# Input projection of the gated convolution by seven half-block products per block, with modulation chunks in twos and a reordered seam

## What was changed

Two output tiles (a unit) are now one 2 x 2 block product: the K dimension and the tokens are cut in half, and seven products of half blocks (8 k-tiles x 3 matmuls x 288 columns) take the place of eight. The first stage makes two tiles (c, v of block 0) instead of three; the other 62 are 31 units. The token-side combinations are made once, in the place of `x_residual` and `tiles`. The weight-side sums are made per unit by DVE, and DVE also makes `w_lo` in this stage, where POOL now only waits. Block a22 is loaded twice per unit. The results are put together by ACT copies and DVE adds. Modulation chunks go in twos after the products 1 and 5 of a unit, through two buffers. The gated halves are stored to DRAM (`y_park`) and loaded back into `tiles` before the output projection, and `x` is loaded again.

```diff
@@ SP, the loads of a unit
+            def unit_loads(m, u):
+                unit = 2 * m + u
+                load_mod(m, 4 * u + 2)
+                load_mod(m, 4 * u + 3)
+                sp.wait_ge(part_sums, summed(unit, 2))
+                load_part(unit + 1, 3, RS1[:, :], a21_landed)
+                sp.wait_ge(part_sums, summed(unit, 4))
+                load_part(unit + 1, 0, RA11, raw_landed[0])
+                sp.wait_ge(w_lo_ready, operand(m, u, 4).at(1))
+                load_part(unit + 1, 2, RA21[:, :], a21_landed)
+                sp.wait_ge(w_lo_ready, operand(m, u, 5).at(1))
+                load_part(unit + 1, 1, RA12, raw_landed[1])
+                load_mod(m, 4 * u + 4)
+                load_mod(m, 4 * u + 5)
+                sp.wait_ge(w_lo_ready, operand(m, u, 6).at(1))
+                load_part(unit + 1, 3, RA22[:, :], a22_landed)
@@ SP, the seam
+            load_w(Chunk(W_COUT))
+            load_w(Chunk(W_COUT + 1))
+            park_y(m)
+            sp.wait_ge(y_parked, 32 * KT)
+            sp.dma_start(B1[:, 12 * T:], y_park[:, 12 * T:]).then_inc(x_landed[3], 16)
+            sp.wait_ge(w_used, W_COUT)
+            sp.dma_start(X[:, :], x_in).then_inc(x1_back, 16)
@@ POOL
-            with pool.Fori(W_THREE // 2, W_END // 2) as i:
-                rest(Chunk(0, 2, i))
-                rest(Chunk(1, 2, i))
+            pool.wait_ge(w_lo_ready, W_COUT)
+            with pool.Fori(0, (W_END - W_COUT) // 2) as i:
+                rest(Chunk(W_COUT, 2, i))
+                rest(Chunk(W_COUT + 1, 2, i))
@@ PE
+            def product(c, hi, lo, bank, first, last):
+                pe.wait_ge(w_hi_ready, c.at(1))
+                for k in range(HK):
+                    for x in (hi, lo):
+                        pe.matmul(PS[:, bank, 0:HALF], WH[:, c.slot, k * P:(k + 1) * P], x(k),
+                                  start=(first and k == 0 and x is hi), stop=False, skip_group_check=True)
+                pe.wait_ge(w_lo_ready, c.at(1))
+                for k in range(HK):
+                    done = pe.matmul(PS[:, bank, 0:HALF], WL[:, c.slot, k * P:(k + 1) * P], hi(k),
+                                     start=False, stop=(last and k == HK - 1), skip_group_check=True)
+                done.then_inc(w_used, 1)
+            def unit(m, u, mods):
+                n = 2 * m + u
+                a, b, c = (0, 1, 2) if u else (3, 4, 5)
...
+                product(operand(m, u, 0), *B11, a, True, False)
+                modulation(0)
...
+                product(operand(m, u, 1), *T_1, c, True, False)
+                modulation(1)
...
+                product(operand(m, u, 2), *T_2, b, True, False)
+                modulation(2)
+                pe.wait_ge(part_copied, copied_to(n, "p1"))
+                product(operand(m, u, 3), *B21, a, False, True)
+                modulation(3)
+                pe.wait_ge(part_evac, evacuated(n, "u2"))
...
+                product(operand(m, u, 4), *T_3, b, False, False)
+                modulation(4)
+                pe.wait_ge(part_copied, copied_to(n, "p5"))
+                product(operand(m, u, 5), *B22, c, False, True)
+                modulation(5)
+                pe.wait_ge(part_evac, evacuated(n, "u3"))
...
+                product(operand(m, u, 6), *T_4, b, False, True)
+                modulation(6)
-            with pe.Fori(1, KT) as m:
-                n = Chunk(W_CONV - 8, 8, m)
...
-                tile(n, 0)
...
-                ada_half(0, ADA_RING, ada_landed, m * 2 + (ADA0 + 1), 6)
...
-                tile(n + 2, 1)
...
-                tile(n + 4, 0)
-                ada_half(1, ADA_RING, ada_landed, m * 2 + (ADA0 + 2), 6)
...
-                tile(n + 6, 1)
+            def conv_units(m):
+                unit(m, 0, [(), (0, 1), (), (), (), (2, 3), ()])
+                unit(m, 1, [(), (4, 5), (), (), (), (6, 7), ()])
@@ DVE, one unit (ACT rounds the seven operands in the same order, by round_part)
+            def unit(m, u, consume, last=False, first=False):
...
+                part_lo(operand(m, u, 1), RS1[:, :])
...
+                part_sum(RA21[:, :], RA11, RA21[:, :], ALU.subtract, (raw_landed[0], n * 16 + (PART_TURNS + 16)), (part_sums, summed(n, 1)))
+                part_sum(RA11, RS1[:, :], RA11, ALU.subtract, (part_sums, summed(n, 3)), (w_lo_ready, operand(m, u, 1).at(1)))
+                part_lo(operand(m, u, 2), RA11)
+                consume(1)
+                part_lo(operand(m, u, 3), RA12)
+                part_sum(RA12, RA12, RA11, ALU.subtract, (part_sums, summed(n, 2)), (w_lo_ready, operand(m, u, 3).at(1)))
...
+                consume(2)
+                dve.wait_ge(w_used, operand(m, u, 2).at(1))
+                dve.wait_ge(part_copied, copied_to(n, "p1"))
...
+                dve.tensor_tensor(C12[v][:, :], PS[:, b, 0:HALF], P1[v][:, :], ALU.add).then_inc(part_evac, 1)
+                part_lo(operand(m, u, 4), RA21[:, :])
...
+                consume(3)
+                part_lo(operand(m, u, 5), RA12)
+                consume(4)
+                dve.wait_ge(w_used, operand(m, u, 4).at(1))
+                dve.tensor_tensor(C22[v][:, :], PS[:, b, 0:HALF], P1[v][:, :], ALU.add).then_inc(part_evac, 1)
+                part_lo(operand(m, u, 6), RA22[:, :])
+                dve.wait_ge(part_evac, evacuated(n, "u3"))
+                dve.wait_ge(part_copied, copied_to(n, "p5"))
+                dve.tensor_tensor(C22[v][:, :], C22[v][:, :], P5[v][:, :], ALU.add).then_inc(part_evac, 1)
+                dve.wait_ge(w_used, operand(m, u, 5).at(1))
+                dve.tensor_tensor(C12[v][:, :], PS[:, c, 0:HALF], C12[v][:, :], ALU.add).then_inc(part_evac, 1)
+                if not last:
+                    part_lo(operand(m, u, 7), RA11)
+                    part_sum(RS1[:, :], RA21[:, :], RS1[:, :], ALU.add, (a21_landed, n * 32 + (A21_TURNS + 64)), (part_sums, summed(n, 4)))
+                dve.wait_ge(w_used, operand(m, u, 6).at(1))
+                dve.tensor_tensor(C21[v][:, :], PS[:, b, 0:HALF], P1[v][:, :], ALU.add).then_inc(part_evac, 1)
+                dve.wait_ge(part_evac, evacuated(n, "c21"))
+            def part_lo(c, raw):
+                dve.wait_ge(w_hi_ready, c.at(1))
+                dve.tensor_tensor(WL[:, c.slot, :], raw, WH[:, c.slot, :].bitcast(F32), ALU.subtract).then_inc(w_lo_ready, 1)
@@ DVE, the seam
             def project_out(hi_done, ready, s, layer):
                 for t in range(KT):
+                    if t == 6 and not layer:
+                        dve.wait_ge(x_landed[3], 32)
                     rest(t, hi_done, t + 1, ready)
```

More of the change, by code:

```diff
@@ L50 @@
 CH3 = 2 * 3 * P
+CH2 = 2 * 2 * P
+HK = KT // 2
+PROD = 7
+UNITS = 2 * KT - 1
+RING = 6
+FIRST8 = 40
 NM = NB + 1
@@ L58 @@
 W_THREE = KT // 2
-W_CONV = W_THREE + 2
-W_COUT = W_CONV + 8 * (KT - 1)
+W_PRE = KT // 2
+W_COUT = W_PRE + PROD * UNITS
+S_COUT = W_PRE + 4 * UNITS
+PART_TURNS = 16 * (W_PRE // 2)
+A21_TURNS = 16 * (FIRST8 // 8)
 W_KV = W_COUT + KT * 2
@@ L196, in build, with piece @@
         PRS = at("probs_sample", to, [P, PAST + NS])
+        RA21 = at("a21", to, [P, CH])
+        RA11, RA12 = WR[:, 0, :], WR[:, 1, :]
+        ZS = [at(f"silu_z{a}", ro + a * HALF, [P, HALF]) for a in range(2)]
+        def piece(name, k, low):
+            return at(name, po + low * KT * T + k * T + HALF, [P, HALF])
+        P1, P5, C12, C22, C21 = ([piece(f"{n}_{u}", k, u == "v") for u in "vu"]
+                                 for k, n in enumerate(("p1", "p5", "c12", "c22", "c21")))
+        Y = [piece(f"y{a}", 6 + a, 1) for a in range(2)]
+        ADA6 = [ADA_RING[:, j, :] for j in range(2)] + [ADA_FIRST[:, j, :] for j in range(4)] + [RA22, RS1]
+        ring_slot = [c % 8 if c < FIRST8 else (c - FIRST8) % RING for c in range(8 * ADA0)]
+        ring_turn = [ring_slot[:c + 1].count(ring_slot[c]) for c in range(8 * ADA0)]
         RS = [R0, R1]
@@ L218, in halves, with wait, summed, copied_to @@
             return ap.rearrange("p (a n) -> p a n", a=2)
+        def wait(eng, s, value):
+            if not isinstance(value, int) or value > 0:
+                eng.wait_ge(s, value)
+        def summed(n, which):
+            return n * 4 + (1, 3, 2, 4)[which - 1]
+        def copied_to(n, which):
+            return n * 2 + {"p1": 1, "p5": 2}[which]
+        def evacuated(n, which):
+            return n * 5 + {"u2": 1, "u3": 2, "c22": 3, "c12": 4, "c21": 5}[which]
+        def operand(m, u, idx):
+            c = W_PRE + PROD * u + idx
+            return Chunk(c + 2 * PROD * m) if isinstance(m, int) else Chunk(c, 2 * PROD, m)
         def toks(ap):
@@ L318, in conv_loads @@
[L318 to L325, removed]
-            with sp.Fori(1, KT - 1) as m:
-                conv_loads(m, Chunk(W_CONV - 8 + 2, 8, m), False)
-            conv_loads(KT - 1, Chunk(W_COUT - 8 + 2), True)
+            sp.dma_start(PTB[:, :], ptab).then_inc(tables_landed, 16)
@@ new lines, in load_part @@
+            def load_part(unit, part, dst, landed):
```

(235 more changed lines are left out.)

227 lines of the change are left out of this document (134 added, 93 removed).

## The computation

```python
def short_conv_mixer(h, conv_buf, w_in, w_conv, w_out):
    b_g, c_g, v, z = jnp.split(h @ w_in, 4, axis=-1)
    u = c_g * v
    padded = jnp.concatenate([conv_buf.astype(u.dtype), u], axis=1)
    t = h.shape[1]
    conv = w_conv[0] * padded[:, 0:t]
    for k in range(1, CONV_WIDTH):
        conv = conv + w_conv[k] * padded[:, k:k + t]
    y = b_g * conv * jax.nn.silu(z)
    return y @ w_out, padded[:, -(CONV_WIDTH - 1):]
# h = rms_norm(x) * (1 + scale) + shift; x + gate * rms_norm(y @ w_out) goes on to the attention layer,
# with scale, shift, gate from silu(c) @ w_ada, whose columns are the "modulation" stream
```

## Where the time went without the edit

| what | value |
|---|---|
| median of 3 runs | 2300.88 us (2300.33 to 2301.13) |
| profiled execution: its own time, its span | 2301.85 us, 2300.0 us |
| PE busy over the span | 2185.6 us (95%), granted clock 0.975 |
| DVE, ACT, POOL busy over the span | 640.5, 595.8, 665.5 us |
| 400 to 600 us: PE, DVE, ACT, POOL busy | 200.00, 33.69, 34.34, 71.05 us, granted clock 1.00, 147 GB/s |
| 0 to 115 us: PE busy, DMA share | 89.92 us, 0.98 at 387 GB/s |

### One profiled run, no edit

The page is one execution under the profiler, slowest core; times in us unless marked ns, Lnnn a source line. Parts: engine busy times, 40 slices in busy tenths (PEclk is TensorE's granted clock), DMA queues, the critical chain, the costliest instruction groups (busy, mean ns, idle before and its releaser), DMA issues.

```text
span 2300.0 us, 42537 instructions
## 1 busy us (share of the span) xinstructions
PE 2185.6 (95%) x17216; PEld 2036.7 (89%) x17216; DVE 640.5 (28%) x1162; ACT 595.8 (26%) x880; POOL 665.5 (29%) x285
## 2 busy tenths in 40 slices
PE   7899999999999999999989799998899989999995
PEld 5799999999999999999989799998688865569995
DVE  3412211111111111232236811005433442222224
ACT  3121111111111111132224523332443431112221
POOL 0123333333333333333323233332222100003332
PEclk9999999999999999999989899999999999999997
DMA  9944444444444444322212222225223257752223
GB/s 370 405 189 148 146 146 146 146 146 151 160 158 159 152 159 155 113 83 82 82 64 84 118 77 80 82 82 169 84 72 91 91 164 224 236 165 74 82 82 100
DMA packets 99524, 317.30 MB, mean 138 GB/s; under 512 B 10962, under 2 KB 11090, under 8 KB 98706
## 3 DMA queue, kind: packets, MB, share of 16 engines
q1 hardware_dynamic: 98322, 314.25, 39.4%
q0 software_dynamic: 1152, 2.36, 0.6%
HBM read 301.46 MB, written 15.11 MB: 138 GB/s over the span
## 4 chain that ended last, share of the span: by engine, by line
issue 58%; PE 25%; POOL 12%; SPq 2%; DVE 2%; DMA 1%; POOLq 1%; ACT 0%; DVEq 0%; ACTq 0%
POOL w_lo L452 12%; PE ps L488 6%; PE ps L495 3%; PE ps L674 2%; PE ps L689 2%; PE ps L803 2%; PE ps L705 2%; PE ps L834 2%; PE ps L762 2%; SPq L385 1%; SPq L388 1%; PE ps L750 1%; PE ps L868 1%; PE ps L718 1%; DVE tiles L1553 0%
## 5 line engine op out<-in xcount | busy, mean ns | idle before, releaser
L452 POOL TENSOR_TENSOR w_lo<-w_raw,w_hi 128x1024 fp32r<-128x1024 f32 (+1 forms) x273 | 658.2, 2411 | 1602.3 <-ACT w_hi L883 1602.2
L488 PE MATMUL ps<-operand_hi,w_hi 128*128 128x288 f32 x3680 | 1001.0, 300 | 23.8 <-DVE operand_lo L1185 18.9
L488 PE MATMUL ps<-operand_lo,w_hi 128*128 128x288 f32 x3680 | 996.3, 297 | 0.0
L488 PEld LDWEIGHTS ps<-operand_hi,w_hi 128*128 128x128 f32 x3680 | 695.7, 189 | 33.1 <-issue 23.8
L488 PEld LDWEIGHTS ps<-operand_lo,w_hi 128*128 128x128 f32 x3680 | 694.8, 189 | 0.1
L883 ACT ACTIVATE w_hi<-w_raw 128x1024 fp32r<-128x1024 f32 (+1 forms) x273 | 287.7, 1054 | 1247.0 <-PE ps L495 761.4
L495 PE MATMUL ps<-operand_hi,w_lo 128*128 128x288 f32 x3680 | 525.6, 295 | 0.0
L495 PEld LDWEIGHTS ps<-operand_hi,w_lo 128*128 128x128 f32 x3680 | 501.1, 188 | 0.0
L1265 DVE TENSOR_TENSOR acc<-acc,tmp 128x576 f32<-128x576 f32 x32 | 77.8, 2430 | 303.8 <-ACT tmp L949 303.8
L1130 DVE TENSOR_SCALAR u_sample<-small 128x16 f32 x16 | 4.4, 275 | 367.9 <-PE ps L495 360.9
L527 PE MATMUL ps<-ada_ring,small 128*32 128x128 f32 x2560 | 83.1, 277 | 11.9 <-DMA ada_ring<-adastream 11.5
(11 more groups left out here) (220 smaller groups left out, 2024.4 us busy)
## 6 DMA issues: line engine op xcount, KB each, us to landing
w_raw<-wstream SPq DMA_DIRECT2D x265, 512.0 KB, 3.3
ada_ring<-adastream SPq DMA_DIRECT2D x160, 512.0 KB, 5.9
ada_first_ring<-adastream SPq DMA_DIRECT2D x32, 512.0 KB, 8.4
page_t<-pages SPq DMA_DIRECT2D x48, 320.0 KB, 3.3
page_latent<-pages SPq DMA_DIRECT2D x56, 256.0 KB, 3.0
page_t_end<-pages SPq DMA_DIRECT2D x16, 320.0 KB, 3.4
x_residual<-x_in SPq DMA_DIRECT2D x4, 1152.0 KB, 10.1
y_out<-x_residual SPq DMA_DIRECT2D x1, 4608.0 KB, 15.7
```

The lines of the kernel that those rows point to most:

```text
L452: pool.tensor_tensor(WL[:, n.slot, 0:width], WR[:, n.slot, 0:width], WH[:, n.slot, 0:width].bitcast(F32), ALU.subtract).then_inc(w_lo_read ...
L488: pe.matmul(PS[0:cols, 2 * p + a, 0:HALF], WH[:, c.slot, kk * cols:(kk + 1) * cols], x[:, k * T + a * HALF:k * T + (a + 1) * HALF], start= ...
```

## Measured

Change in run time: -2.9%.

The changed kernel takes 2234.32 us (median of 4 runs, 2230.55 to 2235.96) against 2300.61 us for the kernel before: a ratio of 0.971, 95% interval 0.9693 to 0.9726, 66 us less. The profiled execution took 2234.94 us, its span is 2233.1 us.

The account below looks back on a forecast made before the run. The prediction took PE alone to bound the convolution stage: 86 us of matmuls saved, less 16 to 21 us for stalls, token combinations, switches and the seam, about 68 us. It forecast 2232 us, between 2214 and 2262 us.

Parts of the forecast that it names:

- 86 us by the forecast: Convolution stage: 61 tiles of 96 matmuls become 31 units of 168; the 648 that go are worth 86 us.
- A unit costs PE about 24.3 us: Convolution stage: 168 matmuls at 0.133 us plus 1.95 us for half a modulation block, about 24.3 us.
- twice as many switches to modulation: Units of the convolution stage: PE's switching to modulation twice as often takes 4 us off the gain.
- The modulation work stays: Convolution stage: only convolution matmuls go, modulation work is unchanged; no loss was put for it.
- the third tile that leaves the first stage brings little: First stage: one tile fewer gains little, as transfers fill that stage; no size given.
- Token combinations: Start of the first unit: their last splits come as it starts, taking 5 us off the gain.
- 3 to 8 us of stalls over all units: Units of the convolution stage: PE is nearly unbroken, with 3 to 8 us of stalls in all.
- DVE needs 20 to 22 us of 24.3: Each unit: DVE's operations, adds, taps, gate, turns and semaphores total 20 to 22 us, within PE's 24.3.
- strongest way to the other side: Units: DVE's in-order list takes 27.5 us each, 99 us lost, time about 2315 us; slower was given 0.06.
- The seam's wait stays about as it is: Seam before the output projection: PE's wait of 5.0 us stays about the same.
- x costs 4 us: Seam: 4.6 MB of x go ahead of weight chunks, 12 us of transfer, taking about 4 us off the gain.
- 16 to 21 us off the 86: Whole kernel: stalls, token combinations, switches and seam together reduce the 86 us gain by 16 to 21, leaving about 68.

## Looking back

### Why the prediction came out, and which of its steps missed

**Main cause.** PE bounds the convolution stage, and the change takes matmuls from it: 31 units of 168 in place of 61 tiles of 96, 648 fewer at 0.133 us, 86 us by the forecast; the stage got 73.9 us shorter. Shown by two runs: with an eighth product of 24 matmuls put back into every unit the kernel took 2334.57 us, 100 us more, which is 31 units x 3.19 us; and with DVE's weight sums cut to 8 of 1,024 columns a unit stayed at 24.64 us. From 165 to 870 us of the changed kernel PE has no wait at all. The forecast was 2232 us, the time is 2234.32 us.

The traces split the difference at four points (modulation chunks are the other work that PE does in this stage; 1.0 us of the 8.3 is the last two of them, which stand behind the last unit):

| stretch | before, us | after, us | difference |
|---|---|---|---|
| start to the first matmul of the stage of tiles or units | 127.6 | 124.0 | -3.7 |
| that stage | 846.8 | 772.9 | -73.9 |
| its last product to the first matmul of the output projection | 4.9 | 8.3 | +3.3 |
| output projection, to its column sums | 212.0 | 215.2 | +3.2 |
| the rest | 1108.7 | 1112.8 | +4.1 |
| span | 2300.0 | 2233.1 | -66.9 |

The last stretch has unchanged work and took between 1106.5 and 1112.8 us in the kernels tried here, so its 4.1 us can't be laid to the change.

**Point by point.**

- *A unit costs PE about 24.3 us, and twice as many switches to modulation 4 us more over all.* Right: a unit takes 24.64 us. The old pass of a block was over its sum too: 384 matmuls and 3.9 us of modulation make 55.0, it took 55.35. Over the stage that is 10 against 5 us, so the switches cost about 5 us.
- *The modulation work stays, and the third tile that leaves the first stage brings little.* Missed in size. Four modulation chunks moved behind the first stage (2,048 matmuls of this kind follow it, not 1,984), which costs the units about 2 us; the first stage got 3.7 us shorter, 2.5 us of it the wait for DVE that ended it before.
- *Token combinations, 5 us as the first unit starts.* Right in kind, low in size: the first unit takes 32.2 us, 7.6 us more than a later one. PE waits 2.5 us for the rounded weight sum and 2.8 us for the first add of results, which stand behind the splits of the token combinations (1.35 and 2.55 us) in DVE's list. A further 1.8 us is clock: 0.94 granted from 130 to 160 us.
- *3 to 8 us of stalls over all units.* Missed: none. From 165 to 870 us no wait of PE is listed.
- *DVE needs 20 to 22 us of 24.3.* The sum was high: 518.46 us busy of 705, 18.1 us a unit. The large parts were right (1.22 us for 1,024 columns, 0.46 us per add). Taps, gate and turns came to about 3.3 us by the mean times of their groups, where 4 to 5 us were put; the 2 us put for semaphores stand in no row, as busy time doesn't hold them. The weak step was to weigh DVE's total against the unit: with four more additions of 256 columns ahead of each weight sum, 5.4 us a unit, a unit took 27.4 us and the kernel 2320.91 us, slower than before, though DVE had been idle for 6.5 us a unit. The third operand of a unit is ready only 1.3 us before PE takes it. So the forecast's strongest way to the other side, a DVE list of 27.5 us a unit, was about 5.4 us of DVE work away.
- *The seam's wait stays about as it is, x costs 4 us.* Missed: the wait ahead of the output projection grew from 5.0 to 7.3 us, since the first weight chunk of the projection queued behind the parked tiles and landed late. Two waits of 1.2 and 1.7 us followed, the second one behind the load of x. With that chunk issued earlier and x loaded in quarters the first wait fell to 4.15 us and the last one vanished; the time was 2230.75 us.

The total came out partly by luck. The forecast took 16 to 21 us off the 86, and 19 were lost, but in other places: about 7.6 us in the first unit (5 forecast), 5 at the switches (4), 2 for the moved modulation (none), 5.5 at the seam and in the output projection (4), and nothing to stalls in the units (3 to 8). The 3.7 us gained in the first stage and the 4.1 us lost in unchanged work cancel. These sizes are read one by one; they add up to 20 or 21 us.

DVE's first split at the seam took 2.38 us where one takes 0.75 us, beside POOL's split of a weight chunk (901.99 us, 2.36 us long). The kernel before, whose POOL splits weight chunks all along, shows this in an add of 128x36; the changed kernel's POOL is idle in the unit stage (the kernel before, 0 to 1010 us, then the changed one, 100 to 900 us):

```profile
L1163 DVE TENSOR_TENSOR mod<-ada_turned,small 128x36 f32 x16 | 36.1, 2259 | 0.0
```

```profile
L1393 DVE TENSOR_TENSOR mod<-ada_turned,small 128x36 f32 x14 | 2.8, 197 | 3.8 <-DVE ada_turned L1389 3.8
```

In the kernel before, 15 of these 16 adds start 0.4 us into a split on POOL, take 2.4 us and end just behind it; the one that meets no split takes 0.19 us. The Trainium skill, in "GPSIMD Engine Reference", section 1, Specifications, says that GpSimd shares its SBUF interfaces with VectorE, with contention for VectorE instructions that have two SBUF inputs; the trace agrees, with 2.26 against 0.20 us for the same add. In the unit stage DVE's splits and weight sums, with two SBUF inputs, keep to 1.22 us.

### What to carry to other kernels

Where PE is busy throughout at full clock, trading one product in eight for elementwise sums pays at the matmul pace, so long as the helping engines deliver each operand in time; here it took 74 us from a stage of 847 us. Count an in-order engine's slack not by its idle time but by the margin of the next operand that PE waits for: here 6.5 us of idleness stood beside a margin of 1.3 us. Before and after such a stage look at the DMA queue's order: a chunk that is needed first must be issued before the bulk that is needed later; here that was worth 3.1 us of PE's wait.

### What the hardware showed that was not expected

After PE's wait of 7.3 us at the seam the granted clock was 0.50, that is 1.2 instead of 2.4 GHz, for about 6.8 us, and matmuls of 288 columns came every 0.24 us instead of 0.132. After the wait of 5.0 us in the kernel before it was 0.50 too (979 to 985 us). With the seam's loads moved, PE waited 4.15 us and the clock stayed low for about 13 us, still 0.57 on the mean of 910 to 915 us: the earlier start by 3.7 us was worth 2.7 us at the projection's end. Short waits of 0.88 and 0.79 us fell into that time, and one of 1.16 us into the 6.8 us of the changed kernel; that they held the clock down longer is not shown. The Trainium skill, in "TensorE: Matmul & The Clock Gate", part 1, What's actually happening, says that throttled is the default and that activity lifts it; the rows here agree with that, 0.50 after the wait and 1.00 from 915 us on.
